# A two-layer hybrid decoder step: decay rows as cumulated rows with rounded products, normaliser states through transposes, and a reordered last norm

## The edit

- The decays of gdn and ssd are cumulated once as rows: six small plain products give 4 rows of 288 for each mixer in PSUM, and VectorE copies them into a rounded part (rows 0 to 3) and a remainder (rows 32 to 35) of one tile.
- Each head's decay rows then come from one rounded product over 36 rows and both chunks (256 columns), instead of two plain products of 128. The query side takes four rounded products of 160 columns instead of twelve plain ones, and `Gb` with its three copies is gone.
- The mlstm's rows are split in the same way, the first part on ScalarE and the remainder on VectorE (`m_lows`); the spread rows of the query side are exponentiated by ScalarE behind the product.
- The normalisers are loaded as rows at the start (`nIn`), turned on TensorE and copied into `Sx1`; at the end of the mixers they are turned back and stored as rows.
- The mlstm's sample states are decayed on ScalarE, 16 small operations in two parts, not on GpSimd. Its norm sums stand ahead of `sample_add`, and gdn's part of the first output product ahead of them.
- The first norm's squares are summed on VectorE and pass TensorE once, not eight times.
- The loads of layer 1 and the stores of the mlstm states wait for a later point of the FFN.

```diff
@@ -252,7 +253,7 @@
         cst = sb("cst", [P, CONST_W])
-        masks = sb("masks", [P, 2 * P + NS])
+        masks = sb("masks", [P, 4 * P + NS + H])
         x = sb("x", [P, KT, T])
@@ -335,15 +336,18 @@
         aT = sb("aT", [P, 3, H])
-        aH = sb("aH", [H, T])
-        mH = sb("mH", [H, T])
-        urow = sb("urow", [P, T])
-        r2row = sb("r2row", [P, T])
-        mL, mPv = urow[0:H, :], r2row[0:H, :]
-        mR = rrow[0:H, :]
+        mrows = sb("mrows", [P, 3, T])
+        aH, mH, urow = mrows[0:H, 0, :], mrows[0:H, 2, :], mrows[:, 1, :]
+        r2row, r2rowR = sb2("r2row", [P, T])
+        mL, mPv = rrow[0:H, :], lnr[0:H, :]
+        mR = urow[0:H, :]
         eI = aH
+        CUM = {"gdn": 0, "ssd": HD}
+        cumR = {m: r2rowR[at:at + NS + H, :] for m, at in CUM.items()}
         eD = mPv
         mm = sb("mm", [H, DEPTH, NB])
+        nIn = sb("nIn", [4 * H, DEPTH, 2, HD])
+        nOut = sb("nOut", [34, P])
         mmc = sb("mmc", [H, NB])
@@ -359,15 +363,17 @@
         Snat = part(whigh[:, 1, :], 0, 2, NB, HD)
+        PART = {"gdn": slice(0, NS + H), "ssd": slice(HD, HD + NS + H), "ml": slice(0, NS + H)}
+        m_splitR = part(whighR[:, 1, :], 1024, 3, T)
         KX = part(whigh[:, 0, :], 0, 2, NB * HD)
         XX = sb("XX", [P, 2, 8, HD])
         tmask = part(lastTf, 0, 2, 4, HD)
         at_full = part(xPf, 0, 2, 2, 2, P)
         XX2 = sb("XX2", [P, 2, NS])
-        at2 = sb("ATs", [P, NS])
-        tm2 = sb("Tms", [P, NS])
+        at2 = ssum[:, 3 * HD:3 * HD + NS]
+        tm2 = ssum[:, 3 * HD + NS:4 * HD]
         cols = sb("cols", [P, 10])
-        tokm = sb("tokm", [P, 2, HD])
+        tokm = part(ssum, HD, 2, HD)
         TOKM = {"ret": 0, "gdn": 1, "ssd": 0, "ml": 1}
@@ -397,12 +403,22 @@
         level4 = C("level4").rearrange("p (k n) -> p k n", k=2)
-        identR, negR, neg4R = (masks[:, o:o + w].bitcast(F32R) for o, w in ((0, P), (P, P), (2 * P, NS)))
+        identR, negR, pairR, neg4R, headR = (masks[:, o:o + w].bitcast(F32R)
+                                             for o, w in ((0, P), (P, P), (2 * P, 2 * P), (4 * P, NS), (4 * P + NS, H)))
         retI = C("ret_inter").rearrange("p (a n) -> p a n", a=2)
         tail = C("ret_tail").rearrange("p (c h) -> p c h", c=3)
         dup = C("dup").rearrange("p (b n) -> p b n", b=2)
         bmask = C("bmask").rearrange("p (b n) -> p b n", b=4)
         sel2 = C("sel2").rearrange("p (a n) -> p a n", a=2)
+
+        def head_sel(part_, h):
+
+            return headR[part_, h:h + 1].broadcast_to([NS + H, P])
+
+        def pair_sel(part_, a):
+
+            return pairR[part_, a * P:(a + 1) * P]
+
         sign = C("sign")
...
@@ -761,10 +777,8 @@
             def norm_first():
-                for k in range(KT):
-                    pe.wait_ge(sem("x_squared"), k + 1)
-                    n = mm(ps[:, 4, 0:T], ones, y[:, k, :], k == 0, k == KT - 1)
-                n.then_inc(sem("norm_sum"), 1)
+                pe.wait_ge(sem("squares_added"), 1)
+                mm(ps[:, 4, 0:T], ones, ssum[:, :]).then_inc(sem("norm_sum"), 1)
@@ -812,6 +826,7 @@
                         g = tr(B(6, NC, NB * 3)[:, t, :], hist[:, t, :])
+                    g = tr(ps[:, 6, 256:272], nIn[:, l, :, :].rearrange("p t d -> p (t d)"))
                     g.then_inc(sem("hist_turned"), 1)
@@ -828,6 +843,10 @@
                     mm(cb[:, 2, :], C("tri_s"), G[:, 2, :])
+                    for c, (o, L) in enumerate(CH):
+                        for m, at in CUM.items():
+                            mm(ps[at:at + H, 3, 160 + o:160 + o + L], G[0:L, c, DC[m]:DC[m] + H],
+                               C("tri" if c < 2 else "tri_s")[0:L, 0:L])
                     mm(tb[:, 0, :], ones, G[:, 0, :])
@@ -951,13 +970,9 @@
                     need("decay_ready", l, "gdn", 2)
-                    for n in range(4):
-                        e = ps[:, 5 + n // 2, 160 * (n % 2):160 * (n % 2) + 160]
-                        mm(e[:, 0:P], Gb[:, 0, 2 * n:2 * n + 2, :].rearrange("p s d -> p (s d)"), C("tri"))
-                        mm(e[:, P:], Gb[:, 1, 2 * n:2 * n + 2, :].rearrange("p s d -> p (s d)"),
-                           C("tri_s")[:, 0:NS])
-                        mm(ps[:, 5, 320 + n:321 + n], Gb[:, 0, 2 * n:2 * n + 2, :].rearrange("p s d -> p (s d)"),
-                           ones[:, 0:1])
+                    for bank, m in ((5, "ssd"), (6, "gdn")):
+                        for a in range(2):
+                            mm(ps[:, bank, 160 * a:160 * a + 160], pair_sel(PART[m], a), cumR[m][:, P:T])
                     mm(ps[:, 6, 320:336], C("blsel", NS), Gx[:, 0:16])
@@ -977,8 +992,9 @@
                             tr(ps[0:L, bank, (3 * n + c) * H:(3 * n + c) * H + H], row[:, o:o + L])
+                    hold(sem("m_rows_arg"), 2 * l1)
                     for a in range(2):
-                        mm(ps[:, bank, 64 + 160 * a:224 + 160 * a], sel2[0:H, a, :], eI[:, P:T])
+                        mm(ps[:, 5, 160 * a:160 * a + 160], pair_sel(PART["ml"], a), m_splitR[PART["ml"], 0, P:T])
                     for h in range(H):
@@ -1015,15 +1031,11 @@
                         mm(ps[:, bank, :], identR, bc(negR, 1, 4), True, False)
-                        for i in range(2):
-                            for a in range(2):
-                                h = slot_of(m, c, a)
-                                out = ps[:, bank, (2 * i + a) * P:(2 * i + a + 1) * P]
-                                if m == "ml":
-                                    g = mm(out, C("nident", H)[:, h:h + 1].broadcast_to([H, P]), mH[:, i * P:i * P + P], False, i == 1 and a == 1)
-                                else:
-                                    at = DC[m] + h
-                                    g = mm(out, G[:, i, at:at + 1].broadcast_to([P, P]), C("tri"), False, i == 1 and a == 1)
+                        for a in range(2):
+                            h = slot_of(m, c, a)
+                            out = ps[:, bank, :].rearrange("p (i a n) -> p i a n", i=2, a=2)[:, :, a, :]
+                            row = m_splitR[PART[m], 2, 0:SEQ] if m == "ml" else cumR[m][:, 0:SEQ]
+                            g = mm(out, head_sel(PART[m], h), row.rearrange("p (i n) -> p i n", i=2), False, a == 1)
                     else:
@@ -1179,7 +1191,7 @@
                     for t in range(2):
-                        g = mm(ps[:, bank, 256 + t * L:256 + (t + 1) * L], sel2[0:H, t, :], mR[:, o:o + L])
+                        g = mm(ps[:, bank, 256 + t * L:256 + (t + 1) * L], pair_sel(PART["ml"], t), m_splitR[PART["ml"], 1, o:o + L])
                     g.then_inc(sem("den_done"), 1)
...
@@ -1317,8 +1329,8 @@
                 new_values(1, 2)
+                hold(sem("m_tok_read"), 2 * l1)
                 out("ret", 0, 5)
-                hold(sem("m_tok_read"), l1)
                 ml_decays(0)
@@ -1409,12 +1421,12 @@
                 after("qx_ready", "ml")
-                out_part(l, 0, ("ret",))
+                out_part(l, 0, ("ret", "gdn"))
+                sums("ml", (1, 7))
                 after("raw_made", "ml", 1)
                 after("state_last", "ml")
                 sample_add("ml")
-                sums("ml", (1, 7))
-                out_part(l, 0, ("gdn", "ssd"))
+                out_part(l, 0, ("ssd",))
                 out_part(l, 1, ("ret", "gdn", "ssd"))
@@ -1422,6 +1434,8 @@
                     g = tr(ps[0:27, (4, 5, 7)[t // 4], (t % 4) * P:(t % 4 + 1) * P], last[:, t, :])
+                tr(ps[0:16, 7, 2 * P:3 * P], Sx1[:, :, :, HD:].rearrange("p b h o -> p (b h o)"))
+                g = tr(ps[0:2, 7, 3 * P:4 * P], S1["ml"][:, :, HD:].rearrange("p a o -> p (a o)"))
                 g.then_inc(sem("last_turned"), 1)
@@ -1668,7 +1682,8 @@
                         A(er[:, 2 * n:2 * n + 2, :], B(5 + n, 2, 160), ACT.Exp)
-                    A(decP[:, 0:4], ps[:, 5, 320:324], ACT.Exp)
+                    A(decP[:, 0:4].rearrange("p (b n) -> p b n", b=2),
+                      ps[:, 5:7, 0:320].rearrange("p b (n c) -> p b n c", n=2)[:, :, :, P - 1], ACT.Exp)
                     A(decS[:, 0:32], ps[:, 6, 320:352], ACT.Exp).then_inc(sem("er_read"), 1)
@@ -1774,6 +1789,13 @@
                     A(cols[:, 9:10], ps[:, bank, P + HD:P + HE], ACT.Abs).then_inc(sem("floor_ready"), 1)
+
+                def samples_decayed(pairs):
+                    for bp in range(4)[pairs]:
+                        for h in range(H):
+                            v = SX["ml"][:, bp, h, :]
+                            g = A(v, v, ACT.Copy, scale=decS[:, 48 + bp * H + h:49 + bp * H + h])
+                    return g
@@ -1819,12 +1841,16 @@
                 copy_values("ret", 5)
-                act.wait_ge(sem("m_rows_arg"), l1)
-                A(eI[:, :], eI[:, :], ACT.Exp)
+                act.wait_ge(sem("m_rows_arg"), 2 * l1 - 1)
+                act.wait_ge(sem("proj_done"), l1 * NPT)
+                A(m_splitR[0:H, 0:2, :], mrows[0:H, 0:2, :], ACT.Copy)
```

(95 more changed lines are left out.)

## The program it belongs to

```python
# ssd
cum = jnp.cumsum(dtc * A, axis=1)
seg = cum[:, :, None, :] - cum[:, None, :, :]
lmat = jnp.exp(jnp.where(tri[None, :, :, None], seg, -jnp.inf))
y = einsum(scores, xc) + einsum('bthn,bhpn->bthp', cc, h) * jnp.exp(cum)[..., None]
# gated delta: the same form, gam = exp(where(tri, diff, -inf)), and q * exp(cum)
# mlstm
m_t = jnp.maximum(b + mm[..., None], jnp.max(dmat, axis=-1))
wts = jnp.exp(dmat - m_t[..., None])
inter = jnp.exp(b + mm[..., None] - m_t)
den = jnp.sum(qk, axis=-1) + inter * jnp.einsum('bhtd,bhd->bht', qh, nm)
hout = num / jnp.maximum(jnp.abs(den), jnp.exp(-m_t))[..., None]
cm = cm * cs[..., None, None] + einsum(ws, kh, vh)
nm = nm * cs[..., None] + jnp.einsum('bhs,bhsd->bhd', ws, kh)   # the normalisers
x = x + rmsnorm(mix, ns[3])
```

## The kernel as it stood

| what | value |
|---|---|
| time, median of 3 (lowest to highest) | 1470.14 us (1463.31 to 1470.44) |
| profiled execution: its time, its span | 1471.4 us, 1469.6 us |
| TensorE busy / VectorE / ScalarE / GpSimd | 1390.0 / 840.6 / 583.7 / 110.9 us |
| mean granted clock | 0.949 |
| chain that ended last: TensorE / DMA / VectorE | 88% / 4% / 4% |
| `ps<-cst,onfin` 128x32, 16 records (query side) | 2.5 us |
| `ps<-aH,cst` 4x160, 8 records (query side, mlstm) | 2.8 us |
| DMA packets, those under 512 B | 205947, 29380 |
| all waits of TensorE for VectorE's `big` L2385 (mlstm chunk 1 divided) | 3.6 us, 2 times |

### Profiler output for the unedited kernel

The page is one execution under the profiler, slowest core; times in us unless marked ns, Lnnn a source line. Parts: engine busy times, 40 slices in busy tenths (PEclk is TensorE's granted clock), DMA queues, the critical chain, the costliest instruction groups (busy, mean ns, idle before and its releaser), DMA issues.

```text
span 1469.6 us, 28314 instructions
## 1 busy us (share of the span) xinstructions
PE 1390.0 (95%) x11568; PEld 1325.8 (90%) x11568; DVE 840.6 (57%) x1269; ACT 583.7 (40%) x843; POOL 110.9 (8%) x157
## 2 busy tenths in 40 slices
PE   5899998999999989999989999989999898999997
PEld 4899998999976889999989999989998688999995
DVE  4455546756535774554575554577572478555454
ACT  4233334563223543333443333446322345333342
POOL 5400000000010025000000000000000200300000
PEclk9999999999987989999999999999998878999997
DMA  7854454332311339454444554434222113845440
GB/s 212 176 169 157 153 171 152 115 116 90 122 34 38 111 98 201 161 168 158 132 157 158 170 171 158 158 116 144 87 88 84 37 47 112 183 155 171 152 163 33
DMA packets 205947, 193.85 MB, mean 132 GB/s; under 512 B 29380, under 2 KB 203924, under 8 KB 205728
## 3 DMA queue, kind: packets, MB, share of 16 engines
q1 hardware_dynamic: 200432, 184.50, 40.3%
q0 software_dynamic: 4496, 6.09, 2.9%
q10 hardware_dynamic: 928, 1.95, 0.4%
HBM read 186.32 MB, written 6.19 MB: 131 GB/s over the span
## 4 chain that ended last, share of the span: by engine, by line
PE 88%; DMA 4%; DVE 4%; ACT 2%; issue 1%; SPq 1%; ACTq 0%; DVEq 0%
PE ps L621 85%; DMA ring<-in_ffn_w_up 3%; PE ps L624 2%; DVE ring_r L1936 1%; SPq L577 1%; DMA big<-in_x_prompt 1%; DVE y L1945 1%; ACT whigh_r L1482 1%; DVE x L2004 0%; DVE y L2003 0%; DMA arena<-in_state_ret 0%; ACT lnr L1506 0%; DVE big L2384 0%; ACT r2row L1507 0%; ACT hdn L1498 0%
## 5 line engine op out<-in xcount | busy, mean ns | idle before, releaser
L1936 DVE TENSOR_TENSOR ring_r<-ring,whigh_r 128x2048 fp32r<-128x2048 f32 (+1 forms) x166 | 371.5, 2239 | 343.3 <-ACT whigh_r L1482 343.1
L1482 ACT ACTIVATE whigh_r<-ring 128x2048 fp32r<-128x2048 f32 (+1 forms) x166 | 310.6, 1871 | 364.5 <-PE ps L621 334.7
L621 PE MATMUL ps<-hdn,ring_r 128*128 128x288 f32 x2016 | 333.1, 299 | 0.0
L621 PE MATMUL ps<-hdn,whigh_r 128*128 128x288 f32 x1888 | 303.4, 302 | 9.6 <-DVE ring_r L1936 9.5
L621 PEld LDWEIGHTS ps<-hdn,ring_r 128*128 128x128 f32 x2016 | 295.6, 193 | 0.3
L621 PEld LDWEIGHTS ps<-hdn,whigh_r 128*128 128x128 f32 x1888 | 269.7, 192 | 12.3 <-issue 10.8
L621 PE MATMUL ps<-y_r,whigh_r 128*128 128x288 f32 x1792 | 275.5, 297 | 0.0
L621 PEld LDWEIGHTS ps<-y_r,whigh_r 128*128 128x128 f32 x1792 | 252.3, 189 | 0.0
L621 PE MATMUL ps<-big_r,whigh_r 128*128 128x288 f32 x800 | 125.3, 298 | 0.0
L621 PEld LDWEIGHTS ps<-big_r,whigh_r 128*128 128x128 f32 x800 | 112.1, 188 | 0.8
L621 PE MATMUL ps<-arena_r,whigh_r 128*128 128x288 f32 x704 | 109.4, 296 | 0.0
(11 more groups left out here) (438 smaller groups left out, 1337.4 us busy)
## 6 DMA issues: line engine op xcount, KB each, us to landing
ring<-in_ffn_w_gate SPq DMA_DIRECT2D x44, 1024.0 KB, 5.3
ring<-in_ffn_w_up SPq DMA_DIRECT2D x44, 1024.0 KB, 5.3
ring<-in_ffn_w_down SPq DMA_DIRECT2D x32, 1024.0 KB, 4.8
ring<-in_w_in SPq DMA_DIRECT2D x30, 1024.0 KB, 5.1
ring<-in_ffn_w_down SPq DMA_DIRECT2D x16, 768.0 KB, 4.2
ring<-in_w_out SPq DMA_DIRECT2D x8, 1024.0 KB, 5.0
cst<-in_const POOLq DMA_DIRECT2D x1, 1953.5 KB, 10.2
big<-in_x_prompt ACTq DMA_DIRECT2D x2, 512.0 KB, 8.8
```

The costliest lines, as they stand in the source:

```text
L621: return pe.matmul(out, lhsT, rhs, start=start, stop=stop, **k)
L1482: A(high(pos)[:, 0:rows * 256], ring[:, s, 0:rows * 256], ACT.Copy)\
L1936: return TT(out, in_, high, ALU.subtract)
```

## Measured

New time over old: 0.9863, so faster.

| | before | changed |
|---|---|---|
| median (lowest to highest) | 1470.29 us (1463.31 to 1471.61) | 1446.67 us (1442.63 to 1454.53) |
| ratio, 95% interval | | 0.9863 (0.9834 to 0.9892) |
| profiled execution: its time, its span | 1471.4, 1469.6 us | 1442.63, 1440.8 us |

The profiled execution of the changed kernel is the fastest of its four, and that of the kernel before lies above its median, so the differences of the two traces, 28.8 us in all, are somewhat larger than those of the medians, 23.6 us, and of the ratio, 20 us (16 to 24).

The account below looks back on a forecast made before the run. It took the kernel as bound by what TensorE executes, 1390.0 of 1469.6 us busy. Gains of 17 (decay rows), 3 (start) and 2 (normalisers, earlier norm sums), or 22 us, gave 1448 us, range 1434 to 1463.

Parts of the forecast that it names:

- main term: Mixers, TensorE: 34 us of plain decay products replaced by cheaper ones, 23 us less, of which 17 us counted as gain.
- everything else: Start, normalisers and earlier norm sums: terms of 3 and 2 us added to the 17 us of the mixers.
- a quarter of the rest for waits: Mixers: a quarter of the 23 us turned into waits, as VectorE gets remainders, ScalarE copies and 32 small decays.
- The price of a rounded product: Mixers, TensorE: 44 rounded products of 128 to 256 columns cost some 6 us, from 0.16 us per 288 columns.
- The cumulated rows: Mixers, TensorE: 12 plain products, 24 records at 0.16 us, which with the six transposes add about 5 us.
- the strongest way to a slower kernel: Mixers: clock held at 0.50 for another 40 us gives back 20 us; with a new wait, near 1478 us; slower 0.05.
- a new wait on the split rows: Mixers: joins the low clock in the slower case near 1478 us; no size of its own given.
- The normalisers: Normalisers' four-byte packets go, which the weight loads beside them may feel by 1 or 2 us.
- The first norm: Start: one plain sum replaces eight taking 6.65 us; VectorE's last addition and ScalarE's table load limit the gain to 3 us.
- The last norm: Mixers' norm sums placed earlier: about as much as the normalisers' 1 or 2 us.

## Looking back

### Why the prediction was right in its number and wrong in its main term

The time came out at 1446.67 us where 1448 was forecast. That the number fits is luck: the sum had 17 us for the decay rows, which measured alone gave 3.5, and 5 us for everything else, which measured alone gave 21 to 23. The two errors cancelled.

The main cause of the measured gain is the waits and the traffic, not the decay arithmetic: with all of the change but the decay part the kernel took 0.9842 of the time before, with the decay part alone 0.9976.

**The main term: 17 us from the decay products. It failed.** The forecast priced the plain products of the decay rows by their busy time (34 us), took off what replaces them, and a quarter of the rest for waits. With the decay part alone changed, the kernel took 0.9976 of the time before (0.9953 to 1.0000), 3.5 us less; with all but the decay part it took 0.9842 (0.9808 to 0.9877), by the ratios the whole gain of the changed kernel (0.9863). On top of the other parts the decays may be worth a little more: with ssd's prompt decays alone left plain the kernel took 1444.60 us, 5.6 us less than with none of the decay part in the same rounds.

The stretch from the first cumulating product to the output product holds all of this work. Its time in TensorE's records, summed over both layers, each record counted from its start to the start of the next, and idle time apart:

| kernel | decay products, us | all other products | idle | both stretches |
|---|---|---|---|---|
| before | 28.2 | 286.3 | 21.0 | 335.5 |
| decay part alone changed | 12.5 | 291.5 | 25.2 | 329.3 |
| all but the decay part changed | 27.1 | 282.0 | 21.3 | 330.3 |
| changed | 11.1 | 292.2 | 18.7 | 322.0 |
| changed, the 44 products plain | 26.6 | 298.5 | 19.7 | 344.8 |

What became of the main term:

- The 34 us were too many. A group's busy time has the end of its last record in it, which overlaps the next product. Eight records of 1.05 us before stand 0.81 us from their start to the next mask:

```profile
319.31 1.05 PE L621 MATMUL ps<-cst,G 128*128 128x128 f32 x8
320.12 0.48 PE L621 MATMUL ps<-masks 128*128 128x512 f32 x1
```

  From start to start the decay products before took 28.2 us and those after 11.1, so some 17 us were there to win before any wait, and not 23.

- The clock. In the mixers the granted clock goes between 1.00 and 0.50 (2.4 and 1.2 GHz). In the stretch of the table it averages 0.91 and 0.92 in the two layers with all but the decay part changed, and 0.89 in the changed kernel. At two levels that is (1 - 0.91) x 2 x 166 = 30 us at 1.2 GHz and 26 us without, 35 and 35 with them: 14 us more at half speed, which by this estimate cost about 7. The other products, the same in both kernels, took 10.2 us longer by the table. The mean clock of whole executions agrees: 0.958 to 0.960 in four with all but the decay part, 0.948 to 0.955 in the changed kernel's four; and a median of 0.952 in the kernel before, 0.9465 with the decay part alone. The place is seen in layer 1. Before, the clock was low while ssd's plain products ran and full behind them; now it stays low behind the rounded ones, though TensorE is busy without a gap. Kernel before, then the changed one (window, PE, weight loads, VectorE, ScalarE, GpSimd, clock, DMA):

```profile
1126.00:1132.00 6.00, 6.00 (x47) 5.37 (x46) 1.59 (x12) 1.57 (x6) 0.00 (x0) 0.62 0.01 3
1132.00:1140.00 8.00, 8.00 (x119) 6.37 (x115) 2.81 (x8) 2.63 (x11) 0.00 (x0) 1.00 0.27 59
```

```profile
1106.00:1112.00 6.00, 6.00 (x39) 4.07 (x39) 1.23 (x6) 2.67 (x9) 0.00 (x0) 0.54 0.00 0
1112.00:1118.00 6.00, 6.00 (x45) 4.47 (x45) 0.77 (x2) 1.06 (x3) 0.00 (x0) 0.50 0.39 90
1118.00:1122.00 4.00, 4.00 (x55) 3.32 (x54) 1.26 (x3) 0.01 (x1) 0.00 (x0) 0.50 0.01 1
```

- A wait that was already there. Behind gdn's two decay matrices TensorE waits for VectorE's low part of the next weights. The stretch from the first mask to the next tile is 3.28 us in both kernels (318.98 to 322.26 before, 315.06 to 318.34 after): the products became shorter and the wait longer. The lines are of before, then of after. In layer 0 the tile behind the longer wait also runs at half clock (0.50 from 318.3 to 321.0 us); in layer 1 the same wait of 1.50 us left the clock at 1.00.

```profile
322.26 1.30 PE L621 MATMUL ps<-hdn,whigh_r 128*128 128x288 f32 x8 [0.77 <-DVE ring_r L1936]
```

```profile
318.34 2.26 PE L637 MATMUL ps<-hdn,whigh_r 128*128 128x288 f32 x8 [1.50 <-DVE ring_r L1974]
```

- The price of a rounded product. The forecast took 0.16 us or less for each, 6 us for all, from products of 128 rows and 288 columns; they take 10.9 us, and at full clock two of 36 rows and 256 columns, started at 315.49 with the next mask at 315.92, take 0.43 us. The cumulated rows, forecast at some 4 us, took 1.6, so this error nearly cancels. The quarter of the gain that the forecast gave to waits is of the right size: with the decay part alone TensorE stood idle 4.2 us more.

Which property of the new products goes with the low clock is not shown. With the same 44 products in plain fp32 the kernel took 1460.10 us, 10 us more than with the old decay products and all else changed (1450.22 us), at a mean clock of 0.951 against 0.9595, though the decay products took the same time from start to start (26.6 and 27.1 us). The old products of gdn and ssd had all 128 rows, the new ones have 36. With ssd's prompt decays alone put back to 128-row plain products the kernel took 0.9803 of the time before (0.9771 to 0.9835), no slower than with them rounded; the median clock was 0.960, against 0.954 in the changed kernel, and behind these products it came back to 1.00 earlier, without falling again within 8 us in layer 0 and for 3 to 4 us in layer 1. So the new products bring the lower clock with them, rounded or not, ssd's above all. Rows, order and number of the products changed together, and the rounded product padded to 128 rows was not tried. The Trainium skill, "TensorE: Matmul & The Clock Gate", section "HAM oscillation — how this bites in real kernels", tells of the clock falling because TensorE stands idle between bursts, waiting for data. By that, closed gaps would keep the clock up; this trace does not agree, with 6.00 of 6.00 us busy at 0.50 (1112 to 1118 us, above). Behind a wait of 1.50 us it agrees in one layer and not in the other.

**The clock, told as the strongest way to a slower kernel.** The forecast's way to 1478 us was a clock held low for 40 us more, worth 20 us, and a new wait on the split rows, to which its sum gives some 10 us without a source. The clock was there, about as described, but took back some 7 to 10 us of the decays' gain and not 20. The longer wait for the next weights took back what the shorter products at that place had gained, and the half clock behind it in layer 0 about 1 us more (2.26 against 1.30 us for that tile). Together they could not turn the sum.

**The normalisers: forecast 1 to 2 us. Too small.** With them loaded and stored directly again the kernel was 0.0075 of the time, 11 us (6 to 16), slower. This is the largest single part of the gain. Loaded and stored directly they move as single elements of four bytes beside the weight loads, and TensorE waited for weights in the FFNs: 3.9 us in the first, 2.2 in the second of layer 0, 1.8 in the last one. In the changed kernel 0.4 us is left of these 8. The forecast named the effect on the weight loads but gave TensorE's waits for them no price of their own. With the direct loads and stores alone put back, 2.7, 2.1 and 0.7 us of the waits returned; the rest of the last one may belong to the later point of the stores, which was not tried by itself. The first FFN became 3.2 us shorter. In the 20 us with the first wait, the kernel before and the changed one, which is 2.7 us ahead there:

```profile
60.00:80.00 20.00, 16.12 (x111) 15.91 (x110) 9.32 (x9) 6.75 (x6) 0.00 (x0) 0.91 0.63 195
```

```profile
60.00:80.00 20.00, 19.57 (x148) 19.36 (x147) 10.21 (x13) 6.87 (x6) 0.00 (x0) 1.00 0.74 222
```

The DMA engines moved 195 GB/s there before and 222 after. With the direct loads and stores alone put back it was 212 GB/s, and TensorE was busy for 17.3 of the 20 us:

```profile
60.00:80.00 20.00, 17.29 (x131) 17.09 (x130) 10.30 (x10) 8.07 (x8) 0.00 (x0) 1.00 0.71 212
```

The prediction called the elements four-byte packets; the profile counts only 576 packets less in GpSimd's queue (4496 to 3920), so they do not stand in it as packets of their own, and what each of them costs an engine is not shown here. The Trainium skill, "DMA: Bandwidth & Descriptors", section "Why small descriptors are slow (HBM only)", gives each descriptor fixed bytes and each packet fixed cycles besides its data; this case agrees in direction, by the rates above. Of the 11 us, the first FFN and the second of layer 0 show 5.5 in the profiled execution; the rest is open.

**The first norm: forecast 3 us.** Right in size and reason, as read from the traces: the first FFN product starts at 26.8 us and not at 29.5, with ScalarE's table load ahead of the norm as the new limit. It was not tried by itself.

**The last norm: forecast 1 to 2 us.** Right in kind, too small; the sum had 2 us for this and the normalisers together. With the old order and the sample decays on GpSimd the kernel was 4.6 us slower, which the ratios alone don't clear of noise (-1 to 10 us); but the stretch from the output product to the next FFN went from 38.5 and 38.6 back to 41.7 and 41.8 us, with TensorE's wait of 1.8 us for VectorE's division in each layer. Before the change those two waits were 3.6 us, more than the term.

So the measured 1.4% comes from the normalisers' transfers (11 us), the last norm with the sample decays (4.6 us) and the first norm (some 3 us), and the decays add some 3 to 6 us.

### What to carry to other kernels

Busy time taken from an engine counts only where no other wait ends at the same place: look at the next wait behind the removed instructions, and at the clock of the stretch. Price a group of small products from the start of each to the start of the next; here busy time made 34 us of 28. Small transfers beside a stream of weights cost the stream; price them by the waits of TensorE that they stand beside, not by their bytes. Where a change has several parts, a number that fits says nothing of the parts; each part alone and all but that part tell it.

### What the runs showed of the hardware that was not expected

- In the changed kernel the granted clock fell to 0.50 and stayed there for 16 us with TensorE busy all the time by its records (layer 0, 407 to 423 us), behind rounded products of 36 rows and among plain products of 16 to 128 columns. With ssd's decay products plain and of full height at the same place, the clock was back at 1.00 right behind them, at 412 us in layer 0 and at 1115 us in layer 1, where it fell again 3 to 4 us later.
- A rounded product of 36 rows and 256 columns took 0.215 us at full clock, where one of 128 rows and 288 columns has a pitch of 0.133 us (eight of them start within 1.07 us). It has fewer rows and fewer columns, and yet took longer; what makes it longer was not tried.
- The same products in plain fp32 took 27.2 us in place of 10.9, a factor of 2.5, in stretches whose mean clock was 0.85 and 0.89.
